# A mixture-of-experts layer whose first 32 chunks become a fixed list

## The chip, the cores and the metric

The kernel runs on one core of a Trainium2 chip. The metric is the device time of one execution in microseconds (us). Engines are named as in the profile: PE is TensorE, DVE is VectorE, ACT is ScalarE, POOL is GpSimd, SP is SyncE; "SPq" is SP's queue of transfers.

## The reference

A step of a model with two layers on 128 context tokens and 256 latent tokens (384 together), 1024 channels, all in float32. Each layer mixes tokens (pooling, differential attention, a convolution), projects the result and normalises, and then runs a mixture of experts:

```python
g_w, g_idx = lax.top_k(softmax(t @ router_grp + b), 1)          # 1 of 4 groups
e_sel = take_along_axis((t @ router_exp + b).reshape(-1, 4, 8), g_idx)
top_v, top_i = lax.top_k(e_sel, 2)                              # 2 of its 8 experts
w = g_w * softmax(top_v)
h = silu(t @ w_gate[e]) * (t @ w_up[e])                         # 1024 -> 256, for each chosen e
y = sum over chosen e of w * (h @ w_down[e])                    # 256 -> 1024
```

So each layer has 32 experts and 768 pairs of a token and an expert. The reference's own choices for its inputs, counted per expert: in layer 0 every expert has tokens, and one has more than 64 (72). In layer 1 one expert has no token, and three have more than 64 (87, 100, 71).

## The kernel before

Both layers run as one hardware loop (`Fori`) on every engine, with counting semaphores between the engines. Weights pass through a ring of four slots of 3 MB in SBUF. In a layer SP loads, in this order: the modulation weights (`load_mod(0)`, `(1)`), `w_in`, `w_out`, `load_mod(2)`, `(3)`, and then the experts, gate, up and down of one expert together in one slot. Each load waits for `slot_done` of its slot, which TensorE raises after its last read.

The expert stage works on chunks: up to 64 pairs of one expert. VectorE takes the router's logits, finds the experts, counts the pairs of each, and makes a gather matrix (lines 1518 to 1522) with which TensorE sorts the tokens by expert (line 907). In between it makes the list of chunks, `chunk_tab`, an expert and a first column for each (lines 1524 to 1556); TensorE turns two columns into rows for it (line 882). The list has the chunks of all experts that have pairs. It is run as `rounds` of four chunks (slots 0 to 3) and `halves` of two (slots 0 and 1); both counts depend on the routing and are read into registers on every engine (`rounds_now`, lines 429 to 432). SP waits for the list (line 506) before it asks for the first expert.

A chunk's pass: VectorE copies its 64 columns of sorted x (line 1599, with the column read into a register); TensorE multiplies by gate and up (line 928), ScalarE and VectorE form the hidden rows (1205, 1609), TensorE turns them (938) and multiplies by down (943), which gives the slot back; ScalarE copies out (1200), TensorE turns (954), VectorE places 64 columns into the sorted result (1618). Columns past an expert's last pair belong to the next expert and are written again by its pass. After the last chunk TensorE turns the sorted result (981), sums it back by token (990) and the layer's second normalisation follows (822, 827). Line 625 is the modulation product at the start of a layer.

Of the kernel before, what the change touches and what calls it, by code (L numbers as in the profile page):

```python
# [21 lines left out]
I32 = mybir.dt.int32  # L22
# [43 lines left out]
MAX_CHUNKS = NE + (PAIRS - NE) // W  # L66
MAX_ROUNDS = -(-MAX_CHUNKS // RING)
LISTED = MAX_ROUNDS * RING + 2
# [17 lines left out]
for _name, _n in VECS:  # L86
# [4 lines left out]
              ("rank", NE), ("kk", 1), ("rounds", MAX_ROUNDS), ("inv", 2 * POOL_N)]  # L91


def shape_constants():
# [22 lines left out]
    c["rounds"] = np.tile(np.arange(MAX_ROUNDS) * RING, (P, 1))  # L117
# [40 lines left out]
DVE_STEPS = 208  # L158


def build(nc, g, consts, iota_dram, lam_dram, y_prompt, y_sample, new_k, new_v):
    with ExitStack() as ctx:
# [32 lines left out]

        chunk_tab = sb("chunk_tab", [1, 2, LISTED], I32)
        rounds_tab = sb("rounds_tab", [1, 2, DEPTH], I32)
        before_f = sb("before_f", [1, 2, DEPTH + 1])
        before_tab = sb("before_tab", [1, 2, DEPTH + 1], I32)
# [83 lines left out]
        rnd = sb("rnd", [P, MAX_ROUNDS + 3])  # L283
# [139 lines left out]
        def rounds_before(eng, l):  # L423

            full = eng.value_load(before_tab[0:1, 0, ds(l, 1)], min_val=0, max_val=DEPTH * MAX_ROUNDS)
            halves = eng.value_load(before_tab[0:1, 1, ds(l, 1)], min_val=0, max_val=2 * DEPTH)
            return full, halves, lambda s: full + halves if s < 2 else full

        def rounds_now(eng, l):

            return (eng.value_load(rounds_tab[0:1, 0, ds(l, 1)], min_val=1, max_val=MAX_ROUNDS - 1),
                    eng.value_load(rounds_tab[0:1, 1, ds(l, 1)], min_val=1, max_val=2))
# [26 lines left out]
        def _(sp):  # L459
# [6 lines left out]
            with sp.Fori(0, DEPTH) as l:  # L466
                before, halves_before, slot_before = rounds_before(sp, l)
# [37 lines left out]

                wait(chunks_ready, l, 1, alone=True)
                rounds, halves = rounds_now(sp, l)

                def load_experts(n, first, used):

                    for i in range(n):
                        e = sp.value_load(chunk_tab[0:1, 0, ds(first + i, 1)], min_val=0, max_val=NE - 1)
# [9 lines left out]
                with sp.Fori(0, rounds) as r:  # L522
                    load_experts(RING, r * RING, lambda i: slot_before(i) + r)
                with sp.Fori(0, halves) as r:
                    load_experts(2, rounds * RING + r * 2, lambda i: slot_before(i) + rounds + r)
# [56 lines left out]
        def _(pe):  # L582
# [20 lines left out]
            with pe.Fori(0, DEPTH) as l:  # L603
                before, halves_before, slot_before = rounds_before(pe, l)
# [362 lines left out]
                with pe.Fori(0, rounds) as r:  # L967
                    chunks(RING, r * RING, (before + r) * RING + halves_before * 2, lambda i: slot_before(i) + r)
                with pe.Fori(0, halves) as r:
                    chunks(2, rounds * RING + r * 2, (before + rounds) * RING + (halves_before + r) * 2,  # L970
                           lambda i: slot_before(i) + rounds + r)


                after = (before + rounds) * RING + (halves_before + halves) * 2
# [32 lines left out]
        def _(act):  # L1007
# [14 lines left out]
            with act.Fori(0, DEPTH) as l:  # L1022
                before, halves_before, slot_before = rounds_before(act, l)
# [164 lines left out]
                wait(chunks_ready, l, 1)  # L1188
                rounds, halves = rounds_now(act, l)

# [19 lines left out]
                with act.Fori(0, rounds) as r:  # L1210
                    chunks(RING, r * RING, (before + r) * RING + halves_before * 2, lambda i: slot_before(i) + r)
                with act.Fori(0, halves) as r:
                    chunks(2, rounds * RING + r * 2, (before + rounds) * RING + (halves_before + r) * 2,
                           lambda i: slot_before(i) + rounds + r)
# [18 lines left out]
        def _(dve):  # L1233
# [9 lines left out]
            with dve.Fori(0, DEPTH) as l:  # L1243
                before, halves_before, slot_before = rounds_before(dve, l)
# [263 lines left out]
                step(v.tensor_tensor(start[:, 0:NE], start[:, 0:NE], tot[:, 0:NE], ALU.subtract))  # L1508

# [19 lines left out]
                nchunks = cb[:, NE:NE + 1]  # L1529
                step(v.tensor_copy(nchunks, cb[:, NE - 1:NE]))  # L1530
# [10 lines left out]
                step(v.tensor_scalar(chk[:, 3:4], C["kk"], float(W), chk[:, 2:3], ALU.mult, ALU.add))  # L1541
# [3 lines left out]
                MR = MAX_ROUNDS  # L1545
                step(v.tensor_scalar(rnd[:, 0:MR], C["rounds"], nchunks, None, ALU.is_lt))
                step(v.tensor_reduce(rnd[:, MR + 2:], rnd[:, 0:MR], AX, ALU.add))
                step(v.tensor_scalar(rnd[:, MR:MR + 1], rnd[:, MR + 2:], -1.0, None, ALU.add))
                step(v.scalar_tensor_tensor(rnd[:, MR + 1:MR + 2], rnd[:, MR:MR + 1], float(-RING), nchunks, ALU.mult, ALU.add))
                step(v.tensor_scalar(rnd[:, MR + 1:MR + 2], rnd[:, MR + 1:MR + 2], 2.0, 1.0, ALU.is_gt, ALU.add))  # L1550
                counts = rnd[0:1, MR:MR + 2].unsqueeze(2)
                step(v.tensor_copy(rounds_tab[:, :, ds(l, 1)], counts))
                step(v.tensor_tensor(before_f[:, :, ds(l + 1, 1)], before_f[:, :, ds(l, 1)], counts, ALU.add))
                step(v.tensor_copy(before_tab[:, :, ds(l + 1, 1)], before_f[:, :, ds(l + 1, 1)]))
                wait(chunk_turned, l, 1)
                v.tensor_copy(chunk_tab[:], ps[0:1, 6, 0:2 * P].rearrange("p (i n) -> p i n", i=2)
                              [:, :, 0:LISTED]).then_inc(chunks_ready.sem, 1)

# [30 lines left out]
                rounds, halves = rounds_now(dve, l)  # L1589

                def copy_x(j, done, i, start=False):

                    off = dve.value_load(chunk_tab[0:1, 1, ds(j, 1)], min_val=0, max_val=PAIRS)
                    if start:
                        wait(xs_act, l, KD)
                        wait(xs_dve, l, KD)
                        wait(Pw_ready, l, NT)
                    dve.wait_ge(gu_ready.sem, (done + (i + 1)) * 2)
                    v.tensor_copy(xc[:, i % 2], XsT[:, :, ds(off, W)]).then_inc(xc_ready.sem, 1)

                def chunks(n, first, done, used):
# [11 lines left out]
                    def place(i):  # L1613

                        off = dve.value_load(chunk_tab[0:1, 1, ds(first + i, 1)], min_val=0, max_val=PAIRS)
# [12 lines left out]
                for i in range(2):  # L1628
                    copy_x(i, before * RING + halves_before * 2, i, start=(i == 0))
                with dve.Fori(0, rounds) as r:  # L1630
                    chunks(RING, r * RING, (before + r) * RING + halves_before * 2, lambda i: slot_before(i) + r)
# [39 lines left out]
```

## Time and profile before

| what | before |
|---|---|
| median of 3 runs (lowest, highest) | 1259.55 us (1258.58, 1259.93) |
| profiled execution, first to last instruction (span) | 1257.7 us |
| TensorE matmul busy | 1063.3 us (85%) |
| TensorE weight load busy | 605.6 us (48%) |
| VectorE, ScalarE busy | 419.7 us, 284.7 us |
| DMA | 300.36 MB, mean 239 GB/s |
| chain that ended last | PE 65%, DMA 20%, DVE 6% |

The page divides the span into 40 slices of 31.4 us. Busy time is an average over stages with different limits; the chain of waits says which of them ended last, step by step. Layer 0's expert stage runs from about 330 to 584 us, layer 1's from about 931 to 1185 us.

### The profile page before, as it was taken

The numbers are of one execution on the slowest core, as the hardware profiler recorded it, in microseconds if no ns is written. First come the engines' busy times: TensorE is split into PE (matmuls) and PEld (weight loads), VectorE is DVE, ScalarE is ACT, GpSimd is POOL, SyncE is SP. The second block draws the span as 40 slices with busy tenths as digits, with TensorE's granted clock in tenths as the row PEclk, the third lists the DMA queues.
The fourth block names the chain that finished last, engine by engine and source line by source line (L and its number), as shares of the span: only waits on it lengthen the run. The fifth ranks groups of instructions, "written<-read, shape, count | busy, mean of one in ns | idle before, by whom it ended". The sixth has DMA issues, their size and how long they took to land.

```text
span 1257.7 us, 17279 instructions
## 1 busy us (share of the span) xinstructions
PE 1063.3 (85%) x5662; PEld 605.6 (48%) x5663; DVE 419.7 (33%) x1031; ACT 284.7 (23%) x638; POOL 32.8 (3%) x62
## 2 busy tenths in 40 slices
PE   2699988967888888888979998897789888888893
PEld 1256456534544444445535645653454444444552
DVE  0138553156122222223242854414712222222313
ACT  1200056042111111112050005704221111111304
POOL 4000000010000000000020000000000000000000
PEclk8799989988999999999989998998899999999997
DMA  9962530003799999996457244000189999999201
GB/s 344 394 227 87 193 122 1 1 16 115 314 418 419 416 417 419 418 417 264 188 170 300 101 164 154 2 0 15 72 331 403 417 418 418 417 417 419 94 1 50
DMA packets 70966, 300.36 MB, mean 239 GB/s; under 512 B 5381, under 2 KB 9763, under 8 KB 53505
## 3 DMA queue, kind: packets, MB, share of 16 engines
q1 hardware_dynamic: 68144, 293.98, 58.7%
q0 software_dynamic: 2768, 5.71, 1.4%
q8 instruction: 28, 0.46, 0.2%
q14 instruction: 26, 0.21, 0.1%
HBM read 297.05 MB, written 2.62 MB: 238 GB/s over the span
## 4 chain that ended last, share of the span: by engine, by line
PE 65%; DMA 20%; DVE 6%; issue 3%; SPq 3%; ACT 2%; DVEq 0%; ACTq 0%; POOL 0%
DMA ring<-in_w_down 17%; PE ps L660 12%; PE ps L928 9%; PE ps L943 7%; PE ps L840 7%; PE ps L907 5%; PE ps L990 5%; PE ps L663 3%; PE ps L625 3%; PE ps L827 2%; SPq L475 2%; DMA ring<-in_w_mod 2%; PE ps L822 2%; PE ps L954 1%; PE ps L762 1%
## 5 line engine op out<-in xcount | busy, mean ns | idle before, releaser
L928 PE MATMUL ps<-ring,tail 128*64 128x256 f32 x2176 | 248.5, 384 | 23.8 <-DMA ring<-in_w_down 14.6
L928 PEld LDWEIGHTS ps<-ring,tail 128*64 128x64 f32 x2176 | 166.0, 138 | 105.0 <-issue 43.5
L660 PE MATMUL ps<-uT,ring 128*128 128x384 f32 x448 | 152.5, 499 | 6.6 <-DMA ring<-in_w_in 5.0
L943 PE MATMUL ps<-ring,krow 128*64 128x512 f32 x544 | 131.7, 605 | 26.1 <-DVE krow L1611 26.1
L660 PEld LDWEIGHTS ps<-uT,ring 128*128 128x128 f32 x448 | 86.7, 195 | 64.8 <-issue 5.9
L1200 ACT ACTIVATE tail<-ps 128x512 f32<-128x512 f32 x68 | 40.6, 597 | 183.2 <-PE ps L943 183.2
L1611 DVE COPY krow<-ps 128x128 f32<-128x128 f32 x68 | 19.8, 292 | 176.9 <-PE ps L938 176.9
L907 PE MATMUL ps<-arena 128*128 128x512 f32 (+1 forms) x192 | 67.4, 507 | 11.5 <-DVE arena L1521 11.5
L1618 DVE COPY arena<-ps 128x512 f32 x68 | 47.1, 692 | 86.8 <-PE ps L954 86.8
L1446 DVE SCALAR_TENSOR_TENSOR uT<-ps,modT,uT 128x128 f32<-128x128 f32 x64 | 23.8, 413 | 148.9 <-PE ps L840 88.7
L625 PE MATMUL ps<-ring,sT 128*32 128x384 f32 x512 | 47.9, 530 | 27.7 <-DMA ring<-in_w_mod 24.2
L943 PEld LDWEIGHTS ps<-ring,krow 128*64 128x64 f32 x544 | 33.0, 136 | 77.9 <-DVE krow L1611 39.0
L1323 DVE SCALAR_TENSOR_TENSOR arena<-arena,dw 128x414 f32<-128x414 f32 x118 | 67.6, 646 | 0.0
L990 PE MATMUL ps<-PTw,arena 128*128 128x384 f32 x192 | 64.4, 487 | 1.8 <-DVE arena L1638 1.8
L840 PE MATMUL ps<-arena,ring 128*128 128x384 f32 x192 | 63.6, 486 | 0.0
L1205 ACT ACTIVATE arena<-ps 128x128 f32<-128x128 f32 x68 | 18.8, 277 | 163.6 <-PE ps L928 163.4
L907 PEld LDWEIGHTS ps<-arena 128*128 128x128 f32 x192 | 37.1, 198 | 38.1 <-issue 23.8
L954 PEld LDWEIGHTS ps<-cst,tail 128*128 128x128 f32 x272 | 28.5, 141 | 49.1 <-issue 40.6
L1147 ACT ACTIVATE arena<-uT 128x384 f32<-128x384 f32 x32 | 15.1, 523 | 157.3 <-DVE uT L1452 157.3
L990 PEld LDWEIGHTS ps<-PTw,arena 128*128 128x128 f32 x192 | 36.3, 190 | 27.1 <-ACT arena L1219 2.2
L840 PEld LDWEIGHTS ps<-arena,ring 128*128 128x128 f32 x192 | 36.5, 190 | 25.4
L954 PE MATMUL ps<-cst,tail 128*128 128x128 f32 x272 | 44.6, 287 | 4.2 <-ACT tail L1200 4.2
(257 smaller groups left out, 1009.2 us busy)
## 6 DMA issues: line engine op xcount, KB each, us to landing
ring<-in_w_gate SPq DMA_DIRECT2D x68, 1024.0 KB, 10.7
ring<-in_w_up SPq DMA_DIRECT2D x68, 1024.0 KB, 12.8
ring<-in_w_down SPq DMA_DIRECT2D x68, 1024.0 KB, 14.9
ring<-in_w_mod SPq DMA_DIRECT2D x32, 1536.0 KB, 10.9
ring<-in_w_in SPq DMA_DIRECT2D x8, 1536.0 KB, 15.1
ring<-in_w_out SPq DMA_DIRECT2D x4, 1536.0 KB, 19.0
ring<-in_w_in SPq DMA_DIRECT2D x2, 2048.0 KB, 13.1
ring<-in_w_in SPq DMA_DIRECT2D x4, 512.0 KB, 12.7
```

Of the source, the lines that this page charges most:

```text
L625: last = mm(ps[32 * g_:32 * (g_ + 1), bank, 0:HALF], both, slot[s][:, k, (g_ % 2) * HALF:(g_ % 2 + 1) * HALF], start=(k == 0), stop=(k == ...
L660: last = mm(ps[:, n % 4, 0:T], slot[s][:, k, c:c + P], uT[:, k, :], start=(k == 0), stop=(k == KD - 1))
L663: last = mm(ps[:, n % 4, 0:AW], uT[:, k, rows * P:(rows + 1) * P], slot[s][:, k, c:c + AW], start=(k == 0), stop=(k == KD - 1))
L840: last = mm(ps[:, m % 4, 0:T], wt, mixT[:, k, :], start=(k == 0), stop=(k == KD - 1))
L907: last = mm(ps[:, n % 4, 0:b - a], urow[:, t, k * P:(k + 1) * P], Pm[:, t, a:b], start=(t == 0), stop=(t == NT - 1))
L928: last = mm(ps[W * half:W * (half + 1), i % 2, 0:2 * P].rearrange("p (j f) -> p j f", j=2), xc[:, i % 2, k, :], gate_up_w[i][:, :, k, half ...
L943: last = mm(ps[W * half:W * (half + 1), 3 + i % 2, :], hT[:, i % 2, f * W:(f + 1) * W], down_w[i][:, f, half * 512:(half + 1) * 512], star ...
L954: last = tr(ps[:, 5 + i % 2, c * P:(c + 1) * P], yrow[:, i % 2, c * P:(c + 1) * P], ident)
L990: last = mm(ps[:, m % 4, 0:T], Ysr[:, s, m * P:(m + 1) * P], PTw[:, s, :], start=(s == 0), stop=(s == ST - 1))
L1200: fn(yrow[:, i % 2, :], ps[:, 3 + i % 2, :], ID).then_inc(y_rows.sem, 1)
L1323: conv_own.append(own.add(v.scalar_tensor_tensor(cacc[:, c, :], src, wt, cacc[:, c, :], ALU.mult, ALU.add)))
L1618: v.tensor_copy(YsT[:, :, ds(off, W)].rearrange("p (h c) n -> p h c n", h=2), ps[:, 5 + i % 2, :].rearrange("p (c h n) -> p h c n", c=4, h ...
```

## The change

The list is now fixed for the first 32 chunks: chunk i is the first chunk of expert i, whether it has tokens or not, and all engines run eight rounds of four (`MAIN_ROUNDS`). SP asks for these experts without reading the list. Only further chunks of experts with more than 64 tokens are listed on the chip (`extra_tab`), and they run in turns of two (slots 0 and 1), at least one turn. As a further chunk is now placed after all first chunks, its columns end at the expert's last pair. VectorE writes the 32 first columns into `off_tab` early and the others behind them.

```diff
+MAIN_ROUNDS = NE // RING
+MAX_EXTRAS = PAIRS // (W + 1)
+MAX_TURNS = -(-MAX_EXTRAS // 2)
 def rounds_before(eng, l):
-    full = eng.value_load(before_tab[0:1, 0, ds(l, 1)], ...)
-    halves = eng.value_load(before_tab[0:1, 1, ds(l, 1)], ...)
-    return full, halves, lambda s: full + halves if s < 2 else full
+    turns = eng.value_load(before_tab[0:1, ds(l, 1)], ...)
+    full = l * MAIN_ROUNDS
+    return full, turns, lambda s: full + turns if s < 2 else full
# SP
-wait(chunks_ready, l, 1, alone=True)
-rounds, halves = rounds_now(sp, l)
-        e = sp.value_load(chunk_tab[0:1, 0, ds(first + i, 1)], ...)
+        e = expert(i)
-with sp.Fori(0, rounds) as r:
-    load_experts(RING, r * RING, lambda i: slot_before(i) + r)
-with sp.Fori(0, halves) as r:
-    load_experts(2, rounds * RING + r * 2, ...)
+with sp.Fori(0, MAIN_ROUNDS) as r:
+    load_experts(RING, lambda i: r * RING + i, lambda i: slot_before(i) + r)
+wait(chunks_ready, l, 1, alone=True)
+turns = turns_now(sp, l)
+with sp.Fori(0, turns) as r:
+    load_experts(2, lambda i: sp.value_load(extra_tab[0:1, ds(r * 2 + i, 1)], ...), ...)
# TensorE (ScalarE alike)
-wait(PT_ready, l, 2 * NT)
-wait(chunks_ready, l, 1)
-rounds, halves = rounds_now(pe, l)
+wait(PT_ready, l, 2 * NT, alone=True)
-with pe.Fori(0, rounds) as r: ...
-with pe.Fori(0, halves) as r: ...
+with pe.Fori(0, MAIN_ROUNDS) as r: ...
+wait(chunks_ready, l, 1, alone=True)
+turns = turns_now(pe, l)
+with pe.Fori(0, turns) as r: ...
# VectorE
+own.add(v.tensor_copy(off_tab[0:1, 0:NE], start[0:1, 0:NE]))
-step(v.tensor_scalar(ce[:, 0:NE], tot[:, 0:NE], 0.0, None, ALU.is_gt))
-for j in range(1, -(-T // W)):
+step(v.tensor_scalar(ce[:, 0:NE], tot[:, 0:NE], float(W), None, ALU.is_gt))
+for j in range(2, -(-T // W)):
-step(v.tensor_scalar(chk[:, 3:4], C["kk"], float(W), chk[:, 2:3], ALU.mult, ALU.add))
+step(v.tensor_scalar(chk[:, 3:4], C["kk"], 1.0, float(W), ALU.add, ALU.mult))
+... six more small steps: the column is the smaller of start + 64 * (k + 1) and end - 64
-... nine steps for rounds_tab, before_f, before_tab
+... six steps for turns_tab, before_f, before_tab
-rounds, halves = rounds_now(dve, l)
+wait(chunks_ready, l, 1, alone=True)
-    off = dve.value_load(chunk_tab[0:1, 1, ds(j, 1)], ...)
+    off = dve.value_load(off_tab[0:1, ds(j, 1)], ...)
```

On SP, between the last modulation load and the first expert of a layer, the program before has these rows (TENSOR_LOAD reads a value into a register; ISA and REGISTER_ALU are register and wait instructions):

```order
L431 TENSOR_LOAD rounds_tab
L431 ISA x2
L432 ISA
L432 TENSOR_LOAD rounds_tab
L432 ISA x2
L522 UNCONDITIONAL_BRANCH
L522 ISA
L512 TENSOR_LOAD chunk_tab
L512 ISA x2
L513 ISA
L515 ISA
L515 DMA ring<-in_w_gate 128x2048
```

The same place now, from the last modulation load to the second expert's waits:

```order
L476 DMA ring<-in_w_mod 128x4x768
L520 UNCONDITIONAL_BRANCH
L520 ISA
L513 ISA
L513 DMA ring<-in_w_gate 128x2048
L515 DMA ring<-in_w_up 128x2048
L517 DMA ring<-in_w_down 128x2x1024
L511 ISA
```

The three register loads, and the wait for the list ahead of them, are gone from this place; what is left ahead of an expert's three transfers is the wait for its slot.

On VectorE, between the last copy of sorted x and the first chunk's copy, before:

```order
L1584 COPY arena<-ps 128x256
L431 TENSOR_LOAD rounds_tab
L431 ISA x2
L432 ISA
L432 TENSOR_LOAD rounds_tab
L432 ISA x2
L1593 TENSOR_LOAD chunk_tab
L1593 ISA x2
L1598 ISA
L1599 ISA
L1599 COPY tail<-arena 128x512
```

and now:

```order
L1589 COPY arena<-ps 128x256
L1598 TENSOR_LOAD off_tab
L1598 ISA x2
L1603 ISA
L1604 ISA
L1604 COPY tail<-arena 128x512
```

Of three register loads ahead of the first chunk's copy one is left.

On TensorE, between the last turned rows of a round and the gate product of the first chunk in a turn of two, before:

```order
L954 MATMUL ps<-cst,tail 128x128 x8
L967 REGISTER_ALU
L967 COMPARE_AND_BRANCH
L969 UNCONDITIONAL_BRANCH
L969 ISA
L924 ISA
L925 REGISTER_ALU
```

and now:

```order
L952 MATMUL ps<-cst,tail 128x128 x8
L965 REGISTER_ALU
L965 COMPARE_AND_BRANCH
L433 REGISTER_ALU
L433 TENSOR_LOAD turns_tab
L433 ISA x2
L969 UNCONDITIONAL_BRANCH
L969 ISA
L922 ISA
L923 REGISTER_ALU
```

The register load of the count moved from ahead of the first round to here.

## Rows read from the trace of the kernel before

**Rows 1.** Page, the span in 40 slices: GB/s moved.

```profile
GB/s 344 394 227 87 193 122 1 1 16 115 314 418 419 416 417 419 418 417 264 188 170 300 101 164 154 2 0 15 72 331 403 417 418 418 417 417 419 94 1 50
```

**Rows 2.** Waits of SP's queue: us in total, times, longest.

```profile
SPq L514 <- PE ps L943: 340.7, 60, 26.0
SPq L420 <- DVE chunk_tab L1556: 278.2, 2, 139.5
```

**Rows 3.** Groups by line, 330 to 584 us, then 931 to 1185 us.

```profile
L928 PE MATMUL ps<-ring,tail 128*64 128x256 f32 x1088 | 124.2, 384 | 11.8 <-DMA ring<-in_w_down 7.3 <-DVE tail L1599 3.0 <-issue 1.5
...
L928 PE MATMUL ps<-ring,tail 128*64 128x256 f32 x1088 | 124.3, 384 | 12.0 <-DMA ring<-in_w_down 7.4 <-DVE tail L1599 3.0 <-issue 1.5
```

**Rows 4.** Timeline of SP, gate loads: start, us, what.

```profile
304.12 0.34 SPq L515 DMA_DIRECT2D ring<-in_w_gate  x1
...
342.21 0.34 SPq L515 DMA_DIRECT2D ring<-in_w_gate  x1
```

**Rows 5.** Stretches: length, busy by engine, then PEclk, DMA share, GB/s.

```profile
185.00:210.00 25.00, 19.64 (x131) 16.15 (x132) 13.07 (x36) 19.77 (x64) 0.00 (x0) 0.93 0.01 2
305.00:328.00 23.00, 22.73 (x85) 14.13 (x83) 8.04 (x14) 6.20 (x12) 0.00 (x0) 1.00 1.01 403
330.70:334.00 3.30, 3.26 (x18) 1.95 (x20) 0.43 (x1) 0.00 (x0) 0.00 (x0) 0.55 0.98 405
338.00:342.00 4.00, 3.62 (x26) 1.56 (x23) 0.92 (x3) 0.28 (x1) 0.00 (x0) 1.00 0.00 0
389.00:418.00 29.00, 25.32 (x181) 13.76 (x180) 6.32 (x16) 4.78 (x9) 0.00 (x0) 1.00 1.01 417
1184.70:1190.00 5.30, 5.21 (x48) 5.22 (x48) 3.39 (x6) 3.14 (x6) 0.00 (x0) 1.00 0.01 3
```

**Rows 6.** The chain, 386 to 440 us: start, us, what.

```profile
388.78 17.18 DMA ring<-in_w_down
...
406.19 3.67 PE ps L928 x32
...
436.35 3.67 PE ps L928 x32
```

**Rows 7.** Timeline around layer 0's first chunk, VectorE and TensorE.

```profile
327.77 0.42 DVE L1584 COPY arena<-ps 128x256 f32<-128x256 f32 x1 [4.10 <-PE ps L907]
330.18 0.43 DVE L1599 COPY tail<-arena 128x512 f32 x1 [1.99 <-issue]
...
330.74 8.56 PE L928 MATMUL ps<-ring,tail 128*64 128x256 f32 x64 [3.00 <-DVE tail L1599]
331.03 0.43 DVE L1599 COPY tail<-arena 128x512 f32 x1 [0.42 <-issue]
...
339.94 1.94 PE L943 MATMUL ps<-ring,krow 128*64 128x512 f32 x8 [0.38 <-DVE krow L1611]
```

**Rows 8.** Timeline of layer 0's list, VectorE and TensorE.

```profile
294.98 1.11 DVE L1527 SCALAR_TENSOR_TENSOR tail<-tail 128x32 f32<-128x32 f32 x5
...
298.64 0.15 DVE L1542 TENSOR_SCALAR chk<-chk 128x1 f32<-128x1 f32 x1
...
300.86 0.38 PE L882 MATMUL ps<-cst,chk 128*1 128x128 f32 x2
```

**Rows 9.** Timeline of TensorE, layer 1's turn of two.

```profile
1170.10 7.13 PE L928 MATMUL ps<-ring,tail 128*64 128x256 f32 x64 [0.22 <-issue]
...
1177.87 1.94 PE L943 MATMUL ps<-ring,krow 128*64 128x512 f32 x8 [0.38 <-DVE krow L1611]
...
1180.45 1.94 PE L943 MATMUL ps<-ring,krow 128*64 128x512 f32 x8 [0.38 <-DVE krow L1611]
...
1184.79 5.46 PE L981 MATMUL ps<-cst,arena 128*128 128x128 f32 x48 [0.91 <-DVE arena L1618]
```

**Rows 10.** Timeline of TensorE, end of layer 0 to start of layer 1.

```profile
628.10 5.43 PE L827 MATMUL ps<-arena,cst 128*128 128x384 f32 x16 [1.20 <-ACT arena L1147]
637.04 12.22 PE L625 MATMUL ps<-ring,sT 128*32 128x384 f32 x128 [3.51 <-issue]
```

**Rows 11.** Line 519 from 300 to 345 us, down loads, issue to landing.

```profile
DMA to landing us min/median/max: 8.9/15.6/23.4
```

More of the change, by code:

```diff
@@ L90 @@
 CONST_COLS = [("ident", P), ("ones", P), ("rot", P), ("cos", LAT), ("sin", LAT),
-              ("rank", NE), ("kk", 1), ("rounds", MAX_ROUNDS), ("inv", 2 * POOL_N)]
+              ("rank", NE), ("kk", 1), ("turns", MAX_TURNS), ("inv", 2 * POOL_N)]
 def shape_constants():
@@ L116, in shape_constants @@
     c["kk"] = np.arange(P)[:, None]
-    c["rounds"] = np.tile(np.arange(MAX_ROUNDS) * RING, (P, 1))
+    c["turns"] = np.tile(np.arange(MAX_TURNS) * 2, (P, 1))
     cnt = np.zeros((P, 2, POOL_N))
@@ L965, in chunks @@
                     turn_y(n - 1)
[L967 to L974, printed above, removed]
+                with pe.Fori(0, MAIN_ROUNDS) as r:
+                    chunks(RING, r * RING, (before + r) * RING + turns_before * 2, lambda i: slot_before(i) + r)
+                wait(chunks_ready, l, 1, alone=True)
+                turns = turns_now(pe, l)
+                with pe.Fori(0, turns) as r:
+                    chunks(2, NE + r * 2, (before + MAIN_ROUNDS) * RING + (turns_before + r) * 2,
+                           lambda i: slot_before(i) + MAIN_ROUNDS + r)
+                after = (before + MAIN_ROUNDS) * RING + (turns_before + turns) * 2
                 pe.wait_ge(y_placed.sem, after + 2)
@@ L1208, in chunks @@
                     take(n - 1)
[L1210 to L1214, printed above, removed]
+                with act.Fori(0, MAIN_ROUNDS) as r:
+                    chunks(RING, r * RING, (before + r) * RING + turns_before * 2, lambda i: slot_before(i) + r)
+                wait(chunks_ready, l, 1, alone=True)
+                turns = turns_now(act, l)
+                with act.Fori(0, turns) as r:
+                    chunks(2, NE + r * 2, (before + MAIN_ROUNDS) * RING + (turns_before + r) * 2,
+                           lambda i: slot_before(i) + MAIN_ROUNDS + r)
                 for s in range(ST):
@@ L1548, in _ @@
[L1548 to L1553, printed above, removed]
@@ new lines, in _ @@
+                step(v.tensor_scalar(chk[:, 1:2], C["kk"], nextra, float(PAIRS), ALU.is_ge, ALU.mult))
+                step(v.scalar_tensor_tensor(chk[:, 2:3], chk[:, 2:3], float(-W), chk[:, 1:2], ALU.add, ALU.add))
+                step(v.tensor_tensor(chk[:, 3:4], chk[:, 3:4], chk[:, 2:3], ALU.min))
+                v.tensor_scalar(chk[:, 1:2], chk[:, 3:4], float(PAIRS), None, ALU.min).then_inc(chunk_cols.sem, 1)
+                MT = MAX_TURNS
+                step(v.tensor_scalar(rnd[:, 0:MT], C["turns"], nextra, None, ALU.is_lt))
@@ L1628, in _ @@
                 for i in range(2):
-                    copy_x(i, before * RING + halves_before * 2, i, start=(i == 0))
-                with dve.Fori(0, rounds) as r:
-                    chunks(RING, r * RING, (before + r) * RING + halves_before * 2, lambda i: slot_before(i) + r)
-                with dve.Fori(0, halves) as r:
-                    chunks(2, rounds * RING + r * 2, (before + rounds) * RING + (halves_before + r) * 2,
-                           lambda i: slot_before(i) + rounds + r)
+                    copy_x(i, before * RING + turns_before * 2, i, start=(i == 0))
+                with dve.Fori(0, MAIN_ROUNDS) as r:
+                    chunks(RING, r * RING, (before + r) * RING + turns_before * 2, lambda i: slot_before(i) + r)
+                turns = turns_now(dve, l)
+                with dve.Fori(0, turns) as r:
+                    chunks(2, NE + r * 2, (before + MAIN_ROUNDS) * RING + (turns_before + r) * 2,
+                           lambda i: slot_before(i) + MAIN_ROUNDS + r)
                 for s in range(ST):
```

67 lines of the change are left out of this document (34 added, 33 removed).

## The prediction

> **What bounds the kernel now.** I read the slices of the page first: two stretches of full DMA traffic, about 330 to 570 us and about 930 to 1170 us, with next to nothing moved shortly before each [rows 1]. These are the expert stages. The SP queue's waits say why the traffic starts when it does: twice, 278.2 us in all, SP stood at the wait for the chunk list; after that it waited mostly (340.7 us) for line 943, the down product, to give a ring slot back [rows 2]. Then I asked what the late start of the loads costs TensorE. In each layer line 928 has 1088 matmuls; at 32 per chunk that is 34 chunk passes. In layer 0 the idle time ahead of them is 11.8 us, of which only 7.3 us wait for weights; in layer 1 it is 7.4 of 12.0 [rows 3]. Four experts are asked for from 304.12 us; the DMA engines stand still again from 338 to 342 us, because the ring is full, and the fifth expert is asked for at 342.21 us, when TensorE frees slot 0 [rows 4, 5]. So the head start of the first four loads is already enough. From then on the loop runs at the rate of the transfers: the chain goes from a down product through 17.18 us of loading to the gate product at 406.19, and the same place comes back at 436.35, 30.16 us later: four experts, about 7.53 us each, at 417 GB/s [rows 5, 6]. The end of the stage is therefore (first release of slot 0) plus a fixed run of transfers plus what follows the 32nd expert. An earlier first load doesn't move that; an earlier first *chunk* does, and so does the number of passes.
>
> **The change part by part.**
>
> *Early loads.* SP now asks for experts 0 to 3 as soon as slots 0 to 3 are free, which puts 4 x 7.53 = 30.1 us of transfers per layer into the attention and the output projection, where next to nothing moves (share 0.01 in the attention) [rows 1, 5]. I cost this at nothing, and it gains nothing by itself, as these four were never waited for. The cover is that idle DMA time. Bound if full traffic hurts TensorE there: in the gather stage at share 1.01 TensorE was busy 22.73 of 23.00 us [rows 5], so near 0.
>
> *Fewer register loads ahead of the first chunk.* VectorE's last copy of sorted x starts at 327.77 and the first copy of a chunk at 330.18, 2.41 us later, with three register loads between (two counts, one offset). The second copy comes 0.85 us after the first, with one load [rows 7]. With one load instead of three the first copy follows after 0.85 to 0.95, so about 1.43 us (of 2.41) goes. TensorE waited 3.0 us for this copy, and its own two loads, now gone, lay under that wait. Against it stands the added copy of the offsets ahead of the gather matrix: a small step of the list takes 1.11/5 = 0.22 us [rows 8], so -1.43 + 0.22 = -1.2 per layer. Ahead of the signal for the chunk columns (line 1542, done at 298.64 + 0.15) the list has one step fewer and seven more, with the offsets' copy + 7 x 0.22 = 1.5 us, so near 300.3; TensorE takes it at 300.86 [rows 8]: hidden, with some 0.5 us to spare. Behind it stand one copy more and three steps fewer.
>
> *The clock there.* After those 3.0 us of waiting TensorE ran at 0.55 of full speed (mostly its 1.2 GHz level) from 330.7 to 334; at the end of layer 1's stage, after 0.91 us of waiting, it kept 1.00 [rows 5, 9]. The 64 gate matmuls took 8.56 us there and 7.13 us in a later turn [rows 7, 9]: 1.43 us. The new wait, about 1.6 us, is nearer to 0.91 than to 3.0, so I count the 1.43 as gained. Both layers: 2 x (-1.2 - 1.43) = -5.3; bounds 0 and 2 x (-1.6 - 1.43) = -6.1.
>
> *Layer start.* One register load fewer on each engine. At kernel start SP's loads queue behind earlier traffic: nothing. In layer 1 TensorE stood 3.51 us with no releaser between line 827 and line 625, with two register loads in it [rows 10]; the chain runs through it. One goes: 0.85 (by rows 7) to 1.75 (half of 3.51); I take -1.2, bounds 0 and -1.75.
>
> The Trainium skill (DMA: Bandwidth & Descriptors, Latency and other measured facts) gives a register load from memory a floor of some 600 ns; by it, as an estimate, two loads fewer would give 1.2 us in place of 1.43. The trace's 0.85 stands above that floor, and the sum goes by the trace.
>
> *Main list to further chunks.* TensorE now reads the number of turns between the eighth round and the first turn, where before only 0.22 us passed ahead of it [rows 9]. Queued behind it is the gate product of the 33rd chunk, whose weights have landed. One load, 0.5 to 1.75 us: +0.8 a layer, +1.6 in all; bounds 0 and 3.5. On SP, ScalarE and VectorE the same load falls into longer waits.
>
> *More passes.* The old list held only experts with tokens: layer 0 had 33 chunks, layer 1 31 experts with tokens and 3 further chunks, 34; both ran as 8 rounds of four and one turn of two. Now every expert has a pass, and further chunks come in turns of two, at least one: layer 0 has one further chunk, one turn, 34 passes as before. Layer 1 has 3 (experts with 87, 100 and 71 tokens), so two turns: 36 passes, one for the empty expert and one for padding. Turns use slots 0 and 1 only, so the second turn's weights are asked for after the first turn's down products. By the rows of layer 1's one turn [rows 9]: down of its first chunk ends at 1177.87 + 1.94 = 1179.81. SP answers 0.33 us after such a release (339.94 + 1.94 = 341.88, then the next load at 342.21) [rows 4, 7]: 1180.14. An expert into idle DMA takes from 304.12 to 305.0 + 8.9, 9.8 us [rows 4, 11]: 1189.9. The second, its slot freed at 1180.45 + 1.94 = 1182.39, queues behind: + 7.53 = 1197.5. The gate product starts 0.23 us after landing [rows 6]: 1197.7. From the second gate product to line 981 the turn takes 1184.79 - (1170.10 + 3.56) = 11.13 us: 1208.8, against 1184.79: +24.0. TensorE waits some 6 us ahead of the first and 2 to 4 us ahead of the second gate product, so the second may run at the low clock, +1.43 as above; I take half: +24.7. Lower bound: the turn's length on TensorE alone, 1184.79 - 1170.10 = 14.7; upper bound 26.9, both slow in full.
>
> The Trainium skill (TensorE: Matmul & The Clock Gate, HAM oscillation) says that a loop whose work per tile is shorter than its wait for DMA goes back to the low clock at every tile. It speaks against this second turn; by it the term would be 25.4. The rows after 3.0 us of waiting agree, those after 0.91 don't bear on it.
>
> **Sum**, against the profiled execution's span of 1257.7 us: -5.3 - 1.2 + 1.6 + 24.7 = +19.8, so 1277.5. The median of the runs, 1259.55, is 1.85 us above that span: 1279.4.
>
> **The rivals.**
>
> A, faster: the loads are the limit. For it: the long DMA steps in the chain [rows 6]. If the stage ended a fixed time after its first load, the 30.1 us of moved transfers would go in each layer: 1259.55 - 60.2 + 24.7 = 1224. It decides only if the DMA engines are still at the first four experts when slot 0 comes free; they stood idle then [rows 5]. 3%.
>
> B, the chip's routing gives layer 1 one turn only: 1279.4 - 24.7 = 1254.7, faster. Against it: the 34 passes of before fit the counts, and the three large experts are 7, 23 and 36 tokens above 64. 3%.
>
> C, the second turn's loads are hidden and it costs its TensorE time only: 1279.4 - 10.0 = 1269.4. It would need a free slot, but slots 0 and 1 are read until the first turn's down products. 6%.
>
> D, the early loads disturb the mixer. If 30.1 us of it stretched by a tenth in each layer (6 us in all): 1285. Against it, the gather stage above. 7%.
>
> **How the numbers follow.** The forecast has 81%, with its own range of 1274 to 1286 by the bounds of the terms. C and D widen it to 1269 to 1288; A and B stay out. About 0.2% (2.5 us) is what a measurement of this kernel can tell from no change. Slower: 81 + 6 + 7 less 1 = 93%; within it 1%; faster A and B, 6%.
>
> **What would show it.** In the profile after: experts' loads in both mixers, and no DMA for a while ahead of the first chunk; line 926 (the gate products) with 1088 matmuls in layer 0 and 1152 in layer 1; the first chunk's copy about 1 us after the gather's last copy, and a clock near 1.00 behind it; the rounds still at some 30.1 us; at the end of layer 1 two waits of TensorE for weights, some 6 and 2 to 4 us, and that stage about 20 us longer than layer 0's. It is wrong if layer 1 has one turn, if the rounds become shorter than 30 us, or if the mixer takes longer.

## The result, and the profile after

The changed kernel takes 1277.54 us (median of 4 runs, 1276.17 to 1278.29), the kernel before 1259.7 us on the same chip: ratio 1.0147, 95% interval 1.0133 to 1.0161. The profiled execution's span is 1274.5 us, against 1257.7: +16.8 us; between the medians it is +17.8. The forecast was 1279.4 us, with +19.8 us on the span. One execution in all the runs, of the last experiment, ran at a granted clock of 0.82 where the others have about 0.95 and took 1379.79 us; the ranges and ratios leave it out.

The loads did move. The page's slices of DMA traffic, of the changed kernel:

```profile
GB/s 346 394 242 89 163 193 220 99 16 1 145 418 417 418 418 418 417 312 353 44 325 236 100 167 234 111 114 0 1 252 417 418 418 419 416 417 262 142 1 49
```

In [rows 1] the seventh and eighth slices move 1 GB/s; now they move 220 and 99. Then the traffic stands still until the first chunk frees a slot, and the two long plateaus are as high as before. The waits of SP's queue (us, times, longest) say it in another way:

```profile
SPq L512 <- PE ps L941: 532.2, 62, 93.7
SPq L512 <- PE ps L841: 106.8, 2, 53.5
```

SP's 278.2 us of waiting for the list [rows 2] are gone, and it waits for slots instead: 93.7 us at the longest, from the fourth load to the first down product. Its timeline, gate loads only (start, us, what): three experts' loads begin during the attention (the second is left out), the fourth when the output projection gives its slot back, and the fifth, the one that starts the steady stream, when slot 0 comes free:

```profile
183.62 0.34 SPq L513 DMA_DIRECT2D ring<-in_w_gate  x1
...
187.24 0.33 SPq L513 DMA_DIRECT2D ring<-in_w_gate  x1
242.28 0.33 SPq L513 DMA_DIRECT2D ring<-in_w_gate  x1
337.94 0.34 SPq L513 DMA_DIRECT2D ring<-in_w_gate  x1
```

The fifth was asked for at 342.21 before [rows 4]. So four loads that start some 60 to 120 us earlier bring the fifth forward by 4.27 us only, and that comes from TensorE, which ends its first down product earlier (1.6 us of the 4.27 arose long before and are no step of the change, as the part on why the prediction was right works out). Around the first chunk of layer 0 (VectorE and TensorE, with the idle time ahead and what ended it in brackets):

```profile
326.19 0.42 DVE L1589 COPY arena<-ps 128x256 f32<-128x256 f32 x1 [4.10 <-PE ps L908]
327.34 0.43 DVE L1604 COPY tail<-arena 128x512 f32 x1 [0.72 <-DVE arena L1589]
327.89 7.13 PE L926 MATMUL ps<-ring,tail 128*64 128x256 f32 x64 [1.74 <-DVE tail L1604]
```

From the last copy of sorted x to the first copy of a chunk it takes 1.15 us, against 2.41 in [rows 7]. TensorE waits 1.74 us in place of 3.00, and the 64 gate matmuls take 7.13 us in place of 8.56. Their clock, in the columns of [rows 5]:

```profile
327.90:331.00 3.10, 3.10 (x30) 2.15 (x32) 0.43 (x1) 0.00 (x0) 0.00 (x0) 1.00 0.00 0
```

The granted clock is 1.00 of full speed, where it was 0.55. All of that shortens the kernel. The loss stands at the end of layer 1. The groups of line 926, first from 328 to 584 us, then from 925 to 1210 us:

```profile
L926 PE MATMUL ps<-ring,tail 128*64 128x256 f32 x1088 | 122.8, 381 | 11.4 <-DMA ring<-in_w_down 7.3 <-issue 2.4 <-DVE tail L1604 1.7
...
L926 PE MATMUL ps<-ring,tail 128*64 128x256 f32 x1152 | 132.9, 387 | 18.9 <-DMA ring<-in_w_down 13.7 <-issue 2.4 <-DVE tail L1604 1.7
```

Against [rows 3] layer 0 has its 1088 matmuls and its 7.3 us of waiting for weights as before; layer 1 has 1152, two passes more, and 13.7 us. The chain of waits through layer 1's two turns (start, us, what) shows where these lie:

```profile
1163.06 7.13 PE ps L926 x64
...
1170.83 1.99 PE ps L941 x8
...
1173.09 0.34 SPq L513
...
1173.99 8.91 DMA ring<-in_w_down
...
1183.23 6.49 PE ps L926 x32
...
1190.64 3.67 PE ps L926 x32
...
1201.87 3.17 PE ps L981 x27
```

The first turn starts at 1163.06, with its weights already there. Only when its first down product has read slot 0 does SP ask for the second turn's first expert, at 1173.09; nothing else is moving, and still the gate product waits until 1183.23. From the start of the turns to line 981 it is 38.81 us (1201.87 - 1163.06); before it was 14.69 (1184.79 - 1170.10) [rows 9]: +24.1.

### The profile page after: what moved, and what is told of

Same layout as the page of the kernel before. It is cut to its first block, busy times and chain, and to the rows that moved or that the text cites. A ratio compares the mean times of both kernels' runs of the same rounds, so it can differ in the third digit from the quotient of the medians.

```text
span 1274.5 us, 17260 instructions
## 1 busy us (share of the span) xinstructions
PE 1073.2 (84%) x5752; PEld 610.3 (48%) x5753; DVE 423.8 (33%) x1051; ACT 286.1 (22%) x642; POOL 32.8 (3%) x62
## 4 chain that ended last, share of the span: by engine, by line
PE 64%; DMA 20%; DVE 6%; issue 3%; SPq 3%; ACT 2%; DVEq 0%; ACTq 0%; POOL 0%
DMA ring<-in_w_down 18%; PE ps L661 12%; PE ps L926 10%; PE ps L941 7%; PE ps L841 6%; PE ps L908 5%; PE ps L990 5%; PE ps L664 3%; PE ps L626 3%; PE ps L828 2%; SPq L476 2%; DMA ring<-in_w_mod 2%; PE ps L823 2%; PE ps L952 1%; PE ps L763 1%
## 5 line engine op out<-in xcount | busy, mean ns | idle before, releaser
L926 PE MATMUL ps<-ring,tail 128*64 128x256 f32 x2240 | 255.7, 384 | 30.3 <-DMA ring<-in_w_down 21.0
L926 PEld LDWEIGHTS ps<-ring,tail 128*64 128x64 f32 x2240 | 170.9, 138 | 113.5 <-issue 49.3
L941 PE MATMUL ps<-ring,krow 128*64 128x512 f32 x560 | 135.6, 605 | 26.9 <-DVE krow L1616 26.9
L1614 DVE TENSOR_TENSOR arena<-arena,ps 128x128 f32<-128x128 f32 x70 | 19.6, 280 | 97.1 <-ACT arena L1202 97.1
## 6 DMA issues: line engine op xcount, KB each, us to landing
ring<-in_w_down SPq DMA_DIRECT2D x70, 1024.0 KB, 14.9
```

The lines of the kernel that those rows point to most:

```text
L926: last = mm(ps[W * half:W * (half + 1), i % 2, 0:2 * P].rearrange("p (j f) -> p j f", j=2), xc[:, i % 2, k, :], gate_up_w[i][:, :, k, half ...
L941: last = mm(ps[W * half:W * (half + 1), 3 + i % 2, :], hT[:, i % 2, f * W:(f + 1) * W], down_w[i][:, f, half * 512:(half + 1) * 512], star ...
```

## The experiments

The theory was the prediction's: the early loads are worth nothing, the fewer register loads are worth about 5 us, and the second turn of two costs about 24 us. The rivals were that the early loads gain something that the rest hides or cost something in the mixer (D), that the second turn costs its work alone (C), and that the gain at the first chunk has nothing to do with register loads.

**The early loads alone.** SP again waits for the list before it asks for the first expert; all else is the changed kernel.

```diff
+                wait(chunks_ready, l, 1, alone=True)
                 with sp.Fori(0, MAIN_ROUNDS) as r:
                     load_experts(RING, lambda i: r * RING + i, lambda i: slot_before(i) + r)
-                wait(chunks_ready, l, 1, alone=True)
```

> The changed kernel, but SP waits for the list again ahead of the first expert of a layer; the fixed list of 32, the turns and all else stay. Theory M (the head start of the first four loads is worth nothing, the ring is full in either case when the first chunk starts): the time of the changed kernel, 1277.5 us within 2, first slot-0 reload at about 338 us as there. Rival L (the loads are the limit, and part of the gain in layer 0 and 1 ahead of the turns, 6 to 7 us, comes from the early loads): 1281 to 1290 us, with waits of TensorE for weights in the first round. Rival D (the early loads disturb, or speed, the mixer): its gather starts 1 us or more earlier or later than the 290.9 us of the changed kernel.

1276.76 us (1274.14 to 1277.05), ratio to the kernel before 1.0136 [1.012, 1.0153], span 1274.9 against 1274.5. SP's gate loads and TensorE's first chunk in layer 0:

```profile
301.96 0.34 SPq L513 DMA_DIRECT2D ring<-in_w_gate  x1
...
339.33 0.34 SPq L513 DMA_DIRECT2D ring<-in_w_gate  x1
```

```profile
292.31 8.52 PE L908 MATMUL ps<-arena 128*128 128x512 f32 x18 [5.82 <-DVE arena L1521]
...
329.28 7.13 PE L926 MATMUL ps<-ring,tail 128*64 128x256 f32 x64 [1.74 <-DVE tail L1604]
```

The first load starts 118 us later than in the changed kernel, and the first chunk comes with the same wait, with gate products of the same length and at the same distance from the gather's start (36.97 us here, 36.95 there). The medians are 0.8 us apart, within the spread of either: the loads that were moved ahead are worth nothing that can be measured. Rival D's sign did show, as this gather begins at 292.31 us and that of the changed kernel at 290.94. But the gap is older than the early loads, which begin at 183.62. Line 626 on TensorE, in the changed kernel and then here:

```profile
180.51 2.79 PE L626 MATMUL ps<-ring,sT 128*32 128x384 f32 x32
```

```profile
181.85 2.79 PE L626 MATMUL ps<-ring,sT 128*32 128x384 f32 x32
```

The two are 1.34 us apart here already, and from here to the gather it takes 110.43 us with the early loads and 110.46 without them. In layer 1, from line 626 at its start to the gather, it is 255.77 and 255.60 us. So they cost nothing either, and rival D falls too.

**The second turn alone.** The number of turns is held at one. This leaves out layer 1's third further chunk (the tokens past the 64th of one of its three large experts) and the padding chunk behind it.

```diff
-                step(v.tensor_scalar(rnd[:, MT:], rnd[:, MT:], 1.0, None, ALU.max))
+                step(v.tensor_scalar(rnd[:, MT:], rnd[:, MT:], 1.0, 1.0, ALU.max, ALU.min))
```

> The changed kernel with the number of turns held at one in both layers, which leaves out the third further chunk of layer 1 and the padding behind it (so the tokens of that chunk miss an expert's part). Theory M: layer 1's stage ends 24.1 us earlier (38.8 - 14.7 us from the turn's first gate product to line 981), so 1253.4 us, below the kernel before (1259.7). Rival P (each pass beyond 34 costs a share of the loop, 7.5 us each, and the rest of the loss is elsewhere): 1262.5 us. If the loss came from the early loads or the longer list, the time stays near 1277.

1252.34 us (1249.28 to 1253.81), ratio 0.994 [0.9923, 0.9956]. TensorE at the end of layer 1:

```profile
1164.83 7.13 PE L926 MATMUL ps<-ring,tail 128*64 128x256 f32 x64 [1.09 <-issue]
...
1179.52 5.46 PE L981 MATMUL ps<-cst,arena 128*128 128x128 f32 x48 [0.91 <-DVE arena L1623]
```

The turn is 14.69 us long again, as in [rows 9], and the kernel is 25.2 us below the changed one and 6.4 us below the kernel before on the same chip (1258.7 us). So the change is two things of opposite sign: 6 to 7 us of gain, and one turn. Rival C, by which the turn would have cost 14.7, falls.

**The register loads alone.** VectorE reads the number of turns twice more ahead of the first copy, so that three loads stand there as before.

```diff
                 wait(chunks_ready, l, 1, alone=True)
+                for _ in range(2):
+                    turns_now(dve, l)
```

> The changed kernel with two register loads more on VectorE ahead of the first chunk's copy, as many as before the change; nothing else. Theory M: the first copy comes about 2.4 us after the gather's last copy in place of 1.15, TensorE waits 3.0 us and runs the first gate products at the low clock (8.56 in place of 7.13 us): +1.3 and +1.43 per layer, +5.5 us in all, 1283.0 us. Rival: the loads of weights hide the start of the loop, and the two register loads cost nothing: 1277.5 us. In between, 1280.1, if only the wait comes back and the clock stays.

1283.07 us (1282.67 to 1283.32), ratio 1.0192 [1.0175, 1.0209]: 5.5 us above the changed kernel. TensorE's first chunk, and the stretch behind it in the columns of [rows 5]:

```profile
330.36 8.58 PE L926 MATMUL ps<-ring,tail 128*64 128x256 f32 x64 [2.98 <-DVE tail L1606]
```

```profile
330.00:334.00 4.00, 3.64 (x20) 2.19 (x22) 0.66 (x2) 0.00 (x0) 0.00 (x0) 0.58 0.00 0
```

The wait of 3 us, the low clock and the 8.6 us are back, all three together. In this stretch the DMA engines move nothing (share 0.00), while before they were at 0.98 [rows 5]: the low clock doesn't need the traffic. Two loads of a number cost 1.24 us of waiting and 1.45 us of clock here, and 1.22 and 1.49 in layer 1.

**Where the second turn's cost comes from.** Turns of four chunks on all four slots, in place of two on slots 0 and 1. Layer 0 then works off three padding chunks in its one turn, layer 1 one.

```diff
-MAX_TURNS = -(-MAX_EXTRAS // 2)
+MAX_TURNS = -(-MAX_EXTRAS // RING)
...
-            return full, turns, lambda s: full + turns if s < 2 else full
+            return full, turns, lambda s: full + turns
...
-                    load_experts(2, lambda i: sp.value_load(extra_tab[0:1, ds(r * 2 + i, 1)], min_val=0, max_val=NE - 1),
+                    load_experts(RING, lambda i: sp.value_load(extra_tab[0:1, ds(r * RING + i, 1)], min_val=0, max_val=NE - 1),
```

> The changed kernel with turns of four (slots 0 to 3) in place of two: one turn in each layer, 36 passes in both (three of padding in layer 0). The ninth round's weights are asked for as the eighth round gives its slots back. Theory M (the second turn is dear because its loads wait for the first turn's slots, not because of its passes): layer 1's stage ends 8.9 us earlier, layer 0's 15.3 us later (two passes more at 7.53 us), +6.4: 1283.9 us. Rival P2 (two passes more cost 24 us wherever they are): layer 0 +24, layer 1 unchanged, about 1301 us.

1282.94 us (1280.67 to 1287.2), ratio 1.0202 [1.0182, 1.0223]. TensorE: line 981 of layer 0, then the fourth gate product of layer 1's one turn, and line 981 of layer 1:

```profile
595.23 5.46 PE L981 MATMUL ps<-cst,arena 128*128 128x128 f32 x48 [0.90 <-DVE arena L1623]
...
1193.14 3.67 PE L926 MATMUL ps<-ring,tail 128*64 128x256 f32 x32 [0.60 <-DMA ring<-in_w_down]
...
1206.09 5.46 PE L981 MATMUL ps<-cst,arena 128*128 128x128 f32 x48 [0.90 <-DVE arena L1623]
```

Layer 1, from its first chunk to line 981, is 9.0 us shorter than in the changed kernel (1206.09 - 938.36 = 267.73, against 276.70): the same 36 passes, but the weights of the turn's third and fourth chunk go into slots that were free. TensorE waits 0.60 us ahead of the fourth gate product, where it waited 6.40 us ahead of the third and then ran that one slowly, beside the next load. So 9 of the second turn's 24 us were waiting for weights; most of the rest is the work of two passes. Layer 0 pays for it: its line 981 comes 14.9 us later than in the changed kernel for two padding chunks more. A wider turn is no way out here.

**The list kept, the rounds fixed.** The gain without the turn: the list of the kernel before, which leaves out experts without tokens and for which SP waits, but run as eight fixed rounds of four and then turns of two, so that one count is read in place of two. Diff against the kernel before (SP's part; the other engines alike):

```diff
-                rounds, halves = rounds_now(sp, l)
...
-                with sp.Fori(0, rounds) as r:
+                with sp.Fori(0, MAIN_ROUNDS) as r:
                     load_experts(RING, r * RING, lambda i: slot_before(i) + r)
-                with sp.Fori(0, halves) as r:
-                    load_experts(2, rounds * RING + r * 2, lambda i: slot_before(i) + rounds + r)
+                turns = turns_now(sp, l)
+                with sp.Fori(0, turns) as r:
+                    load_experts(2, NE + r * 2, lambda i: slot_before(i) + MAIN_ROUNDS + r)
```

> The list of before (only experts with tokens, SP waits for it), but run as eight fixed rounds and turns of two as in the changed kernel, so 34 passes in both layers and one register load ahead of the first chunk. Theory M (early loads worth nothing; the gain is the earlier first chunk and the layer start; the loss is the second turn): the changed kernel less 24.1 us, 1253.4 us, about 6 us below the kernel before. Rival L (the gain of 6 to 7 us ahead of the turns comes from the early loads): 1259 to 1261 us.

1253.13 us (1249.13 to 1254.76), ratio 0.9948 [0.9928, 0.9968]: faster than both kernels, 24 us below the changed one. This experiment and the three after it ran on another chip, where the kernel before took 1259.37 us, and 1258.41 us beside the last two. TensorE at the first chunk, at layer 0's turn and at layer 1's:

```profile
330.38 7.13 PE L926 MATMUL ps<-ring,tail 128*64 128x256 f32 x64 [1.74 <-DVE tail L1596]
...
568.16 7.13 PE L926 MATMUL ps<-ring,tail 128*64 128x256 f32 x64 [1.07 <-issue]
...
1165.38 7.13 PE L926 MATMUL ps<-ring,tail 128*64 128x256 f32 x64 [1.05 <-issue]
```

The first chunk is that of the changed kernel, with not one load early; layer 1 has 34 chunks and one turn. The three experiments after it try for what is left: the 0.85 us that the read of the number of turns adds ahead of the turn, and the wait at the first chunk.

**Turns read ahead of the rounds.** TensorE's read of the number of turns is put ahead of the first round, under its wait for VectorE.

```diff
-                wait(PT_ready, l, 2 * NT, alone=True)
+                wait(PT_ready, l, 2 * NT)
+                wait(chunks_ready, l, 1, alone=True)
+                turns = turns_now(pe, l)
...
-                wait(chunks_ready, l, 1, alone=True)
-                turns = turns_now(pe, l)
```

> As h1_list_fixed, with TensorE's register load of the number of turns put back ahead of the first round, where TensorE waits for VectorE's copy (1.74 us in the changed kernel). Theory M: the 1.07 us ahead of the turn go back to 0.2, -0.87 us a layer, 1251.7 us, and the first chunk starts no later. Rival: the load delays the first gate product by up to 0.9 us a layer: no change against h1_list_fixed.

1254.27 us (1249.5 to 1255.23), ratio 0.9953 [0.9935, 0.9971]: a miss. TensorE at the first chunk of layer 0, ahead of the turn, and the stretch behind the first chunk:

```profile
329.86 8.81 PE L928 MATMUL ps<-ring,tail 128*64 128x256 f32 x64 [1.97 <-DVE tail L1596]
...
568.63 7.13 PE L928 MATMUL ps<-ring,tail 128*64 128x256 f32 x64 [0.17 <-issue]
```

```profile
329.80:333.00 3.20, 3.14 (x18) 2.02 (x20) 0.43 (x1) 0.00 (x0) 0.00 (x0) 0.61 0.98 407
```

The 0.9 us ahead of the turn is gone as expected. But the wait grew from 1.74 to 1.97 us and the low clock is back behind it: 8.81 us against 7.13. Layer 0 gains 0.90 and loses 0.23 + 1.68; layer 1, with a wait of 1.94 us, gains 0.88 and loses 0.20 + 1.68. The expectation's rival had the delay but not the clock.

**The first column a constant.** The first chunk begins at column 0, so that VectorE reads no register ahead of its first copy (diff against the kernel with the list kept).

```diff
-                    off = dve.value_load(chunk_tab[0:1, 1, ds(j, 1)], min_val=0, max_val=PAIRS)
+                    off = 0 if start else dve.value_load(chunk_tab[0:1, 1, ds(j, 1)], min_val=0, max_val=PAIRS)
...
-                    v.tensor_copy(xc[:, i % 2], XsT[:, :, ds(off, W)]).then_inc(xc_ready.sem, 1)
+                    v.tensor_copy(xc[:, i % 2], XsT[:, :, 0:W] if start else XsT[:, :, ds(off, W)]).then_inc(xc_ready.sem, 1)
```

> As h1_list_fixed, and the first chunk's column is the constant 0 (the first chunk always starts there), so no register load stands ahead of the first copy. Theory M: the copy follows the gather's last copy after about 0.45 in place of 1.15 us, TensorE waits 1.0 in place of 1.74 us, -0.7 a layer, 1251.7 us against 1253.1. Rival: another wait (TensorE's loop entry, or the 32 padding columns) ends last and nothing changes.

1252.39 us (1250.73 to 1253.86), ratio 0.9951 [0.9938, 0.9964]. VectorE's first copy:

```profile
328.22 0.43 DVE L1596 COPY tail<-arena 128x512 f32<-128x512 f32 x1 [0.32 <-DVE arena L1581]
```

It starts 0.74 us behind the start of the copy before it, which was 1.15, and TensorE waits 1.33 us in place of 1.74. The clock had been full already, so there is only the 0.41 us a layer, where 0.7 was expected, and the median can't show it.

**Turns read inside the gather.** As the last, and TensorE reads the number of turns ahead of the gather's last two groups, where it doesn't wait for the copy.

```diff
+                    if n == 2 * KD - 2:
+                        wait(chunks_ready, l, 1, alone=True)
+                        turns = turns_now(pe, l)
...
-                wait(chunks_ready, l, 1, alone=True)
-                turns = turns_now(pe, l)
```

> As h3_first_column, with TensorE's register load of the number of turns inside the gather, ahead of its last two groups of matmuls. Theory M: 0.87 us a layer less ahead of the turn, as in h2_turns_early, and the first gate products keep the full clock (7.13 us) because TensorE waits only about 1 us: 1250.0 us. Rival: TensorE stands still for the load inside the gather, 0.5 to 0.9 us a layer, and it comes out as h3_first_column.

1252.7 us (1250.95 to 1253.45), ratio 0.9955 [0.9942, 0.9968], span 1249.4, the shortest of the profiled executions. TensorE ahead of layer 0's turn and at its end:

```profile
564.62 7.13 PE L929 MATMUL ps<-ring,tail 128*64 128x256 f32 x64 [0.16 <-issue]
...
579.32 5.46 PE L982 MATMUL ps<-cst,arena 128*128 128x128 f32 x48 [0.92 <-DVE arena L1616]
```

Here the 0.9 us goes and the clock stays full, so layer 0's stage is 251.57 us against 252.50 in the experiment before it. In the medians these last four kernels can't be told apart. All that is shown is that each beats the kernel before by about 0.5%.

## Why the prediction was right, and by how much each step was off

The span grew by 16.8 us where 19.8 were worked out. Cut at the first chunk, at line 981 and at the start of layer 1, in us:

| stretch | forecast | measured | from (before, after) |
|---|---|---|---|
| start to layer 0's first chunk | -1.2 | -2.85 | 330.74, 327.89 |
| to line 981 in layer 0 | -0.63 | -0.54 | 252.94, 252.40 |
| to the start of layer 1 | -1.2 | -1.25 | 53.36, 52.11 |
| to layer 1's first chunk | -1.2 | -1.56 | 294.33, 292.77 |
| to line 981 in layer 1 | +24.07 | +23.28 | 253.42, 276.70 |
| to the end | 0 | -0.28 | 72.91, 72.63 |

**Early loads, forecast 0.** Right, by the first experiment. In the attention TensorE was busy 19.64 of 25 us in both kernels, with a DMA share of 0.01 before [rows 5] and 0.91 after:

```profile
185.00:210.00 25.00, 19.64 (x122) 15.63 (x121) 12.27 (x36) 20.93 (x68) 0.00 (x0) 0.93 0.91 375
```

**Fewer register loads ahead of the first chunk, forecast -1.2 and -1.43 of clock a layer.** Right in the sums, with two terms mis-sized that nearly cancel. The two loads were put at -1.43, which is a slip: a copy 0.85 to 0.95 us after the last one would have given -1.46 to -1.56 of 2.41, and it came after 1.15. From the gather's first matmul to the first chunk it is 1.24 us less in layer 0 (36.95 against 38.19) and 1.29 in layer 1, so a load is worth some 0.63 us and not 0.7 to 0.85. The copy of the offsets ahead of the gather was put at +0.22; in layer 1 the way from line 626 to the gather became no longer (255.77 us against 256.04). The gate product is 1.43 us shorter in layer 0 and 1.49 in layer 1, as forecast. That was partly luck: the clock term was taken in full because a wait of 1.6 us is nearer to 0.91 than to 3.0. The wait became 1.74 us and kept the clock, and the experiment with the turns read ahead lost it behind 1.94 and 1.97 us.

The Trainium skill (DMA: Bandwidth & Descriptors, Latency and other measured facts) puts the least for such a load at some 600 ns, and by that the prediction had 1.2 us for the two, which it set aside for the trace's 0.85 a load. The 1.24 to 1.29 us, and the 1.22 to 1.24 us that two loads put back in the experiment, agree with the page's figure.

The 0.85 ran from the start of one copy to the start of the next, and 0.43 of it was the first copy itself. The last load ahead of the copy was worth less than either of the two: 0.41 us, in the experiment with the constant column.

That the list's columns would be in time was right as well:

```profile
298.25 0.15 DVE L1550 TENSOR_SCALAR chk<-chk 128x1 f32<-128x1 f32 x1
...
299.28 0.38 PE L883 MATMUL ps<-cst,chk 128*1 128x128 f32 x2
```

TensorE takes the columns 0.88 us after they are done. The rest of the first line of the table, some 1.6 us, is no step of the change. It arises in the first layer ahead of the early loads, at two places where TensorE's clock differs between executions. The first is the input projection: the stretch 57 to 60 us of the changed kernel, then of the first experiment, which doesn't differ from it there:

```profile
57.00:60.00 3.00, 2.24 (x7) 1.44 (x8) 2.16 (x8) 3.00 (x8) 0.00 (x0) 1.00 1.04 403
```

```profile
57.00:60.00 3.00, 3.00 (x6) 1.62 (x5) 1.31 (x6) 2.98 (x7) 0.00 (x0) 0.51 1.03 402
```

One has the full clock there and the other the low one (its 1.2 GHz level). The changed kernel starts this projection 1.15 us behind the experiment and is 0.55 us ahead of it from 84 to 166 us. The second place is the stretch 165 to 168 us, with a granted clock of 1.00 in the one and 0.71 in the other, behind which it is 1.3 us ahead. The kernel before is like the second in both (0.53 and 0.74). The gathers begin at 290.94 and 292.31 us; before, it was 292.55. Among the other runs with early loads one begins like the first (290.48 with turns of four) and two like the second (292.51 and 292.19). So executions differ here by up to 2 us where the kernels don't, and the 1.6 us are over half of what the sum was off. What decides the clock in these places stays open.

**Layer start, forecast -1.2.** Measured -1.25: the wait ahead of line 626 fell from 3.51 us [rows 10] to 2.26. That it is so near was partly luck: in the eight experiments, with the same number of register loads there, this wait is 2.26 to 2.75 us, so the step is worth 0.8 to 1.25 us. That it comes from the missing register load was argued and not tested; no experiment put that load back.

```profile
632.40 12.22 PE L626 MATMUL ps<-ring,sT 128*32 128x384 f32 x128 [2.26 <-issue]
```

**Read of the number of turns, forecast +0.8 a layer.** Measured +0.89 and +0.82: ahead of the turn in layer 1 TensorE stands 1.04 us in place of 0.22 [rows 9], and in layer 0, before and after:

```profile
568.99 7.13 PE L928 MATMUL ps<-ring,tail 128*64 128x256 f32 x64 [0.18 <-issue]
```

```profile
565.61 7.13 PE L926 MATMUL ps<-ring,tail 128*64 128x256 f32 x64 [1.07 <-issue]
```

**The second turn, forecast +24.7.** Measured +24.1. From SP's request to the gate product it is 10.14 us (10.03 in the working), to the second gate product 17.55 (17.56), and from there to line 981 11.23 (11.13). The term that failed is the half of 1.43 that was laid on the second gate product for a low clock. TensorE did fall to the low clock in its wait of 6.40 us, but for the first gate product: 6.43 us for 32 matmuls, at a granted clock of 0.50 (its 1.2 GHz level), while the second expert's weights were still on their way. So the second wait, worked out as 2 to 4 us for weights, became 0.97. By the second gate product, which took 3.67 us, the clock was back. The two gate products, and the stretches in the columns of [rows 5]:

```profile
1183.23 6.43 PE L926 MATMUL ps<-ring,tail 128*64 128x256 f32 x32 [6.40 <-DMA ring<-in_w_down]
1190.64 3.67 PE L926 MATMUL ps<-ring,tail 128*64 128x256 f32 x32 [0.97 <-DVE arena L1614]
```

```profile
1183.00:1187.00 4.00, 3.77 (x18) 2.25 (x20) 0.00 (x0) 0.00 (x0) 0.00 (x0) 0.50 1.02 430
...
1190.50:1194.00 3.50, 3.36 (x32) 2.27 (x32) 0.00 (x0) 0.00 (x0) 0.00 (x0) 1.00 0.00 0
```

So the mechanism was there and cost nothing, because it lay beside a load. It was close: VectorE's step behind the slow product (line 1614) ended at 1190.43 us, and the second expert's down load, asked for at 1176.57 us, took the longest of the two times to landing, 13.8 us, so it landed near 1190.4 as well:

```profile
DMA to landing us min/median/max: 8.9/11.4/13.8
```

The experiment without early loads shows this from the other side: its first gate product took 5.28 us and not 6.43, and its second began no earlier after SP's request (17.57 us, against 17.55); it waited 2.12 us for weights instead.

The Trainium skill (TensorE: Matmul & The Clock Gate, HAM oscillation) describes a loop that returns to the low clock at every tile because each tile is shorter than its wait. The first gate product, behind 6.40 us of waiting, agrees. The second waited 0.97 us and is not such a case; the 25.4 us that the prediction worked out by this rule did not come about, as the slow product was the first and ended together with the next load.

**The rivals.** A would have shown shorter rounds or an earlier end of layer 0's stage by 30 us; that stage is 0.54 us shorter, and a round of four still takes 30.14 us:

```profile
522.34 3.67 PE ps L926 x32
...
552.48 3.67 PE ps L926 x32
```

B would have left 1088 matmuls in layer 1; there are 1152. C and D fell in the experiments above.

**The range.** The bounds of the terms, added up, give 1266 to 1290 us; the 1274 to 1286 that the prediction put beside them is narrower and is not their sum. The measured 1277.54 us lies in both. And by the prediction's own terms layer 1's stage had to be 25 us longer than layer 0's, not the 20 named among the signs; it is 24.3 us longer (276.70 - 252.40).

## What to carry to other kernels

A load that starts earlier moves the end only if somebody waited for it: here the four first loads had landed before TensorE wanted them, and what set the pace was the first release of a slot. Before a list that depends on data is made fixed, count the passes that it adds and the slots that they use; here two chunks in a turn that reuses the slots just read cost 24 us, 9 of them waiting, against 6 to 7 us that the change saved elsewhere, and the kernel with the list kept has those without the fixed experts. A read of a register in front of the first instruction of a stage can cost more in the clock behind it than in its own length: here 0.2 us more of waiting and 1.68 us of clock. Under work, inside the gather, it cost neither.

## What the runs showed of the hardware

The clock fell behind waits that differ by little. For the 64 gate matmuls of a first chunk, waits of 1.33 to 1.76 us were followed by full speed (7.13 us), waits of 1.94, 1.97, 2.97, 2.98 and 3.00 us by a granted clock of 0.55 to 0.62 in the 3 to 4 us behind them and 8.56 to 8.81 us. The length of the wait alone doesn't decide it: in the first experiment's second turn a wait of 2.12 us was followed by 3.67 us for 32 matmuls, at full speed:

```profile
1183.57 5.28 PE L926 MATMUL ps<-ring,tail 128*64 128x256 f32 x32 [6.43 <-DMA ring<-in_w_down]
...
1190.97 3.67 PE L926 MATMUL ps<-ring,tail 128*64 128x256 f32 x32 [2.12 <-DMA ring<-in_w_down]
```

What else enters was not settled.
